# When the latent input tiles are asked for at the start of a two-layer hybrid backbone on eight cores

## The chip, the cores and the metric

The kernel runs on all 8 NeuronCores of one Trainium2 chip, one batch sample per core, with no traffic between the cores. The metric is the device time in microseconds (us) of the slowest core. Below, PE is the matmul engine, ACT the activation engine, DVE the vector engine, POOL the GpSimd engine and SP the sync engine, which in this kernel only issues transfers. Each core has 16 DMA engines.

## The reference, cut to what matters

Each sample has 2048 latent tokens and 256 context tokens of width 1024. Each of two layers begins with an adaLN modulation: a matrix product of the conditioning vector with `w_mod` gives shifts and scales, the tokens are RMS-normed, scaled and shifted, and the result goes through one wide input projection `w_in` whose columns feed four mixers and their gates.

```python
def adaln(cvec, w_mod, b_mod):
    m = jax.nn.silu(cvec) @ w_mod + b_mod
    return m.reshape(cvec.shape[0], 6, D_MODEL)
...
    for l in range(DEPTH):
        m_lat = adaln(c, w_mod[l], b_mod[l])
        m_ctx = adaln(c_ctx[None], w_mod[l], b_mod[l])
        ...
        hc = modulate(rmsnorm(cx, norm1[l]), m_ctx[:, 0], m_ctx[:, 1])
        ...
        hl = modulate(rmsnorm(lat, norm1[l]), m_lat[:, 0], m_lat[:, 1])
        zl = hl @ w_in[l]
        kl, vl = kv_heads(zl[..., OFF_K:OFF_SC], k_gain)
        lat = lat + m_lat[:, 2][:, None, :] * token_mixers(zl, kl, vl, *mixer_params, rope, (kc, vc))
        hf = modulate(rmsnorm(lat, norm2[l]), m_lat[:, 3], m_lat[:, 4])
        lat = lat + m_lat[:, 5][:, None, :] * conv_ffn(hf, w_up[l], w_conv_ffn[l], w_down[l])
```

Attention, a 2-D Fourier mixer, a short convolution, pooling, the gated sum and the ConvFFN follow. The change lies in the first 80 us, before any of these.

## The kernel before, in words

Tokens lie along the free dimension, in five tiles: tile 0 is the context (256 columns), tiles 1 to 4 are the latents (512 columns each). A latent tile comes in as two transfers of 1 MB (halves of the 1024 channels), the context tile as two of 0.5 MB. They are issued by SP on its own queue, ahead of some tables (rotary cosines, Fourier matrices).

Weights come through a ring of seven slots, in blocks of 256 columns that POOL issues on another queue; a block is read as 32-bit floats and lands as 512 KB of bf16. The first eleven blocks are modulation blocks 0 to 7 of layer 0 (`wmod`; shift and scale of the first norm), then `win` block 0 (the K and V columns), `win` block 1 (the Fourier columns) and `win` block 2. The first seven are issued at once; block 7 waits until PE is done with block 0, and the three `win` blocks until it is done with blocks 1, 2 and 3.

Every engine's program is a fixed list, run in order, with semaphore waits between the engines. In the opening of layer 0 these lists read:

- PE (`tensor_program`): modulation blocks 0 and 1, the sum of squares of tile 0; blocks 2 and 3, the sum of tile 1; blocks 4 and 5, the sum of tile 2; blocks 6 and 7; then K, V and Fourier projections of tile 0 (`kvf`), the sum of tile 3, `kvf` of tile 1, the sum of tile 4, `kvf` of tiles 2 to 4. All matmuls stand on the helper's line 735.
- ACT (`scalar_program`): the squares of tiles 0, 1 and 2 (line 1098) with the reciprocal roots between them (lines 1102 and 1105); then the shift of tile 0 (line 1119), the squares of tile 3, the shift of tile 1, the squares of tile 4, and only then `kvf` of tile 0, whose first instruction is a square for the K norm (line 1126).
- DVE (`vector_program`): the bias of each modulation block (line 1305), the scale vectors once all eight are there (line 1316), then the scaling of tile 0, 1, ... (line 1341).
- SP (`sync_program`): a table of small parameters, a table of constants, the two halves of the context, the eight latent halves, then two rotary tables, the two small Fourier tables and the first large one, and further tables when their buffers are free. Before the change SP waits once among the latent halves: the fifth one, the first of tile 3, is not issued until modulation block 6 has landed.

A wait in SP's list therefore holds back everything that stands behind it in that list.

Of the kernel before, what the change touches and what calls it, by code (L numbers as in the profile page):

```python
# [204 lines left out]
class Book:  # L205
# [10 lines left out]
    def up(self, sem, *names, frees=(), step=1):  # L216
        n = self.level.get(sem.name, 0) + step
        self.level[sem.name] = n
        for k in names:
            self.stands[k] = (sem.name, n)  # L220
        for k in frees:
            self.ends.setdefault(k, []).append((sem.name, n))
        return sem, step

    def at(self, *name):
        return [self.first.stands[name]] if self.first else []

    def free(self, *names):
        return [x for k in names if k is not None for x in self.first.ends[k]] if self.first else []
# [59 lines left out]
def segs_of(l):  # L289
    return ["lat"] if l == DEPTH - 1 else ["ctx", "lat"]  # L290
# [93 lines left out]
def dft_steps(seg):  # L384

    return [(0, 0), (0, 1)] if seg == "ctx" else [(kt, i) for kt in range(2) for i in range(8)]
# [125 lines left out]
def build_once(first):  # L512
    nc = bass.Bass("TRN2", target_bir_lowering=False, dynamic_dma_scratch_size=4096)
    book = Book(first)
    at, free, up = book.at, book.free, book.up
# [20 lines left out]
    with contextlib.ExitStack() as es:  # L536
# [73 lines left out]
        def mh2_at(name):  # L610
            i = mhp.slot[name]
            return mreg[:, i:i + 2, :]
# [41 lines left out]
        def krope_at(l, ti):  # L654
            o = CB_BAND + 1280 * krp.slot[("krope", l, ti)]
            return cbt[:, o:o + 1024].rearrange("p (a b) -> p a b", a=2)
# [1133 lines left out]
        def sync_program(e):  # L1790
            sp = Queue(e, sems)

            def krope(l, ti):
                n = ("krope", l, ti)
                sp.wait_ge(free(*krp.prior[n]))
                e.dma_start(out=krope_at(l, ti), in_=rope_d[ti - 1]).then_inc(*up(krope_in[krp.slot[n]], n, step=16))

            def dft(l, seg, kt, i):
                n = ("dft", l, seg, kt, i)
                sp.wait_ge(free(*mhp.prior[n]))  # L1800
                if seg == "ctx":
                    e.dma_start(out=mh2_at(n)[:, :, 0:256], in_=dftc_d[i]).then_inc(*up(mh_in[mhp.slot[n] // 2], n, step=16))
                else:
                    e.dma_start(out=mh2_at(n), in_=dftl_d[kt, i]).then_inc(*up(mh_in[mhp.slot[n] // 2], n, step=16))

            e.dma_start(out=smalls[:, :], in_=smalls_d[:, :]).then_inc(*up(sm_in, ("smalls",), step=16))
            e.dma_start(out=cbt[:, 0:CB_BAND], in_=cb_d[:, 0:CB_BAND]).then_inc(*up(cb_in, ("cb",), step=16))
            for ti in range(5):
                if ti == 3:
                    sp.wait_ge(at("wmod", 0, 6))  # L1810
                for h in range(2):
                    dst = cxT[:, 4 * h:4 * h + 4, :] if ti == 0 else latT[:, ti - 1, 4 * h:4 * h + 4, :]
                    src = ctx_d[:, 4 * h:4 * h + 4, :] if ti == 0 else x_d[ti - 1, :, 4 * h:4 * h + 4, :]
                    e.dma_start(out=dst, in_=src).then_inc(*up(x_in[2 * ti + h], ("x", ti, h), step=16))
            for l in range(DEPTH):
                if l:
                    sp.wait_ge(free(("rope", l - 1, 4)), at("ob", l - 1, 7, 4, 7))
                krope(l, 1)
                krope(l, 2)
                if l:  # L1820
                    sp.wait_ge(at("dp", l - 1, len(GROUPS) - 1, 4, 7))
                steps = [(seg, kt, i) for seg in segs_of(l) for kt, i in dft_steps(seg)]
                for st in steps[:3]:
                    dft(l, *st)
                krope(l, 3)
                krope(l, 4)
                for st in steps[3:]:
                    dft(l, *st)
                sp.wait_ge(free(("krope", l, 3), ("krope", l, 4)))
                e.dma_start(out=cbt[:, CB_BAND:NCB], in_=cb_d[:, CB_BAND:NCB]).then_inc(*up(band_in, ("band", l), step=16))  # L1830
                sp.wait_ge(at("pb", l, 1, 16))
                for ti in range(1, 5):
                    n = ("rope", l, ti)
                    sp.wait_ge(free(*rop.prior[n]))
                    e.dma_start(out=ropeq, in_=rope_d[ti - 1]).then_inc(*up(rope_in, n, step=16))
            for ti in range(1, 5):
                for h in range(2):
                    sp.wait_ge(at("nt", DEPTH, 0, ti, 4 * h + 3))
                    e.dma_start(out=out_d[ti - 1, :, 4 * h:4 * h + 4, :], in_=latT[:, ti - 1, 4 * h:4 * h + 4, :]).then_inc(
                        *up(out_in[h], ("out", ti, h), step=16))  # L1840
            sp.wait_ge(at("out", 4, 0), at("out", 4, 1))

        with nc.Block() as block:
            @block.tensor
            def _(e):
                tensor_program(e)

            @block.scalar
            def _(e):
                scalar_program(e)  # L1850

            @block.vector
            def _(e):
                vector_program(e)

            @block.gpsimd
            def _(e):
                gpsimd_program(e)

            @block.sync  # L1860
            def _(e):
                sync_program(e)
# [28 lines left out]
```

## Time and profile before

| | |
|---|---|
| median of 3 runs | 2941.98 us (2941.2 to 3258.05) |
| the profiled execution | 2939.79 us, span of its slowest core 2938.2 us |
| spans of the eight cores | 2916.3 to 2938.2 us |
| PE busy | 2688.1 us, 91% of the span |
| DVE, ACT, POOL busy | 62%, 49%, 16% |
| DMA, whole span | 129.72 MB, mean 44 GB/s |

The profiled execution lies 2.2 us under the median, and 1.6 us of it lie around the span of its slowest core. The long run of the three, 3258.05 us, is a disturbed one. The change concerns the first 80 us alone, where PE is mostly idle and the DMA engines are full, so averages over the span say little about it.

### The profile page before, as it was taken

What the parts mean: (1) busy time and instruction counts of PE and PEld (TensorE: products, weight loads), DVE (VectorE), ACT (ScalarE), POOL (GpSimd) and SP (SyncE); (2) the same over time, 40 slices, a digit from 0 to 9 for tenths busy, and PEclk for the clock granted to TensorE, in tenths of its full rate; (3) what the DMA queues carried; (4) which work ended last, traced back from release to release, by engine and by line L of the source; (5) the groups of instructions that cost most, each with busy time, mean ns of one, the idle gap of its engine ahead of it and who ended that gap; (6) DMA issues with size and microseconds to landing.
All of it is one profiled execution on the core that took longest, in us unless ns stands there. A gap on an engine that the chain in (4) does not pass through costs nothing.

```text
span 2938.2 us, 43384 instructions; the slowest of 8 cores (2916.3 to 2938.2 us)
## 1 busy us (share of the span) xinstructions
PE 2688.1 (91%) x13884; PEld 1211.8 (41%) x13884; DVE 1830.6 (62%) x2473; ACT 1434.3 (49%) x2056; POOL 469.3 (16%) x507
## 2 busy tenths in 40 slices
PE   2798999899999899999987989999999989999995
PEld 1354333245454354555443342222444433444441
DVE  1424565545545598888886135554444568888897
ACT  4537989822224642333247259999222265333233
POOL 0101211134333200000001001111344330000000
PEclk8899999999999999999997789999999999999996
DMA  9423443021211410222102200000222123022202
GB/s 229 89 47 59 77 83 62 15 45 27 46 20 27 72 29 1 44 44 44 30 8 42 68 9 4 4 4 15 46 46 45 27 34 60 1 43 44 44 15 115
DMA packets 42105, 129.72 MB, mean 44 GB/s; under 512 B 4512, under 2 KB 5536, under 8 KB 39840
## 3 DMA queue, kind: packets, MB, share of 16 engines
q0 software_dynamic: 31264, 94.52, 19.9%
q1 hardware_dynamic: 10624, 32.44, 3.3%
q8 instruction: 121, 1.98, 0.3%
q14 instruction: 96, 0.79, 0.1%
HBM read 213.05 MB, written 8.39 MB: 75 GB/s over the span
## 4 chain that ended last, share of the span: by engine, by line
PE 82%; ACT 5%; DVE 5%; DMA 3%; issue 3%; POOL 1%; DVEq 0%; SPq 0%; ACTq 0%; POOLq 0%
PE ps L735 82%; ACT mreg L1230 2%; DMA ring<-wmod 1%; DVE tf L1492 1%; DMA mreg<-dftl 1%; DMA latT<-x 1%; ACT hT L1119 1%; ACT hT L1247 1%; DVE latT L1334 0%; ACT hT L1098 0%; DVE big L1553 0%; ACT mreg L1098 0%; ACT L1102 0%; DVE KTt L1611 0%; DVE rs L1499 0%
## 5 line engine op out<-in xcount | busy, mean ns | idle before, releaser
L735 PE MATMUL ps<-hT,ring 128*128 128x512 bf16 (+1 forms) x6416 | 1456.5, 373 | 25.0 <-ACT hT L1247 7.6
L735 PEld LDWEIGHTS ps<-hT,ring 128*128 128x128 bf16 x6416 | 632.7, 99 | 728.6 <-issue 95.1
L1230 ACT ACTIVATE mreg<-ps 128x1024 bf16<-128x1024 f32 (+1 forms) x584 | 562.3, 1024 | 59.9 <-PE ps L735 47.8
L1240 ACT ACTIVATE tb<-ps 128x512 bf16<-128x512 f32 (+1 forms) x288 | 164.4, 572 | 485.5 <-PE ps L735 474.2
L1131 ACT ACTIVATE pbuf<-ps 128x512 bf16<-128x512 f32 (+1 forms) x396 | 219.8, 569 | 369.2 <-PE ps L735 292.1
L735 PE MATMUL ps<-mreg,VA 128*128 128x512 bf16 (+1 forms) x1168 | 358.8, 385 | 33.5 <-DVE tf L1492 33.1
L1388 DVE SCALAR_TENSOR_TENSOR latT<-ps,vecs,latT 128x512 f32<-128x512 f32 x384 | 281.7, 745 | 81.1 <-PE ps L735 80.5
L1543 DVE TENSOR_TENSOR tf<-ps,tb 128x512 f32<-128x512 f32 (+1 forms) x216 | 142.7, 661 | 281.5 <-ACT tb L1240 111.1
L735 PE MATMUL ps<-big,KTt 64*128 64x512 bf16 (+1 forms) x1168 | 228.9, 387 | 35.7 <-ACT mreg L1230 27.6
L735 PE MATMUL ps<-big,mreg 128*128 128x512 bf16 (+1 forms) x864 | 232.9, 380 | 23.1 <-DVE big L1617 23.1
L1715 POOL TENSOR_TENSOR rs<-rs,tf 128x512 f32<-128x512 f32 (+1 forms) x144 | 173.5, 1205 | 385.4 <-DVE tf L1543 384.6
L1270 ACT ACTIVATE big<-big 128x1280 bf16<-128x1280 bf16 (+1 forms) x88 | 97.7, 1111 | 252.0 <-DVE big L1611 251.9
L735 PE MATMUL ps<-big,VA 128*128 128x512 bf16 (+1 forms) x720 | 197.0, 366 | 0.2 <-DVE big L1617 0.2
L735 PE MATMUL ps<-big,cbt 128*128 128x512 bf16 (+1 forms) x608 | 165.2, 377 | 8.4 <-DVE latT L1388 8.4
L1534 DVE SCALAR_TENSOR_TENSOR latT<-ps,vecs,latT 128x512 f32<-128x512 f32 x256 | 172.0, 741 | 0.4 <-PE ps L735 0.2
L735 PEld LDWEIGHTS ps<-big,KTt 64*128 64x128 bf16 x1168 | 59.4, 93 | 204.3 <-issue 200.5
L735 PEld LDWEIGHTS ps<-mreg,VA 128*128 128x128 bf16 x1168 | 69.1, 97 | 176.9 <-issue 176.4
L735 PEld LDWEIGHTS ps<-big,mreg 128*128 128x128 bf16 x864 | 86.5, 100 | 122.0 <-issue 42.1
L1686 POOL TENSOR_TENSOR tb<-tf 128x512 bf16<-128x512 f32 (+1 forms) x36 | 40.7, 1131 | 550.4 <-DVE tf L1457 527.0
L1131 ACT ACTIVATE big<-ps 128x512 bf16<-128x512 f32 (+3 forms) x145 | 71.8, 535 | 114.3 <-PE ps L735 76.3
L1606 DVE SCALAR_TENSOR_TENSOR big<-pbuf,smalls_sb,big 128x1281 bf16<-128x1281 bf16 (+1 forms) x88 | 118.8, 1350 | 8.1 <-DVE big L1601 0.5
L1606 DVE SCALAR_TENSOR_TENSOR KTt<-pbuf,smalls_sb,KTt 128x1281 bf16<-128x1281 bf16 (+1 forms) x88 | 118.6, 1347 | 4.6
(112 smaller groups left out, 2552.2 us busy)
## 6 DMA issues: line engine op xcount, KB each, us to landing
ring<-wmod POOLq DMA_DIRECT2D x48, 512.0 KB, 6.7
ring<-win POOLq DMA_DIRECT2D x48, 512.0 KB, 7.3
ring<-wup POOLq DMA_DIRECT2D x44, 512.0 KB, 11.2
latT<-x SPq DMA_DIRECT2D x8, 1024.0 KB, 22.2
mreg<-dftl SPq DMA_DIRECT2D x32, 256.0 KB, 3.1
out<-latT SPq DMA_DIRECT2D x8, 1024.0 KB, 4.0
mreg<-wdn POOLq DMA_DIRECT2D x24, 256.0 KB, 8.4
cbt<-wbr POOLq DMA_DIRECT2D x16, 320.0 KB, 11.1
```

What stands on the lines that cost most here:

```text
L735: ins = e.matmul(out, a, b, start=start and i == 0, stop=stop and i == n - 1)
L1119: e.activation(out=hT[:, k, cols(ti)], in_=nt1_at(k, CW[ti]), func=AF.Identity, bias=vecs[:, l, 0 if ti else 1, 1, k:k + 1]).then_inc(*up( ...
L1131: e.activation(out=out, in_=in_, func=AF.Identity, **kw).then_inc(*up(evac_done, name, frees=[pname]))
L1230: e.activation(out=mh2_at(n)[:, :, 0:W], in_=ps[:, b0:b0 + 2, 0:W], func=AF.Exp, scale=0.125).then_inc(*up(exp_done, n, frees=[("s", l, pi ...
L1240: e.activation(out=tb_at(n, CW[ti]), in_=bank("g", l, c, ti, i)[:, 0:CW[ti]], func=AF.Sigmoid).then_inc(*up(gate_done, n, frees=[("g", l, ...
L1270: e.activation(out=hid(j)[:, c], in_=hid(j)[:, c], func=AF.Silu).then_inc(*up(silu_done, ("sl", l, j, p)))
L1388: e.scalar_tensor_tensor(r, bank("dp", l, g, ti, dch)[:, 0:CW[ti]], vecs[:, l, 0 if ti else 1, 5, dch:dch + 1], r, ALU.mult, ALU.add).then ...
L1534: e.scalar_tensor_tensor(r, bank("ob", l, c, ti, dch)[:, 0:CW[ti]], vecs[:, l, s, 2, dch:dch + 1], r, ALU.mult, ALU.add).then_inc(*up(res_ ...
L1543: e.tensor_tensor(out, bank("bo", l, c, ti, i)[:, 0:W], tb_at(("gt", l, c, ti, i), W), ALU.mult).then_inc(*up(mul_done, ("gb", l, c, ti, i ...
L1606: e.scalar_tensor_tensor(dst[:, a1:b], u[:, a1 - 1:b - 1], smalls[:, o:o + 1], dst[:, a1:b], ALU.mult, ALU.add).then_inc(*up(conv_done, (" ...
L1686: e.tensor_tensor(tb_at(("hsq", h), W), qc, qc, ALU.mult).then_inc(*up(sum_done, ("hsq", h), frees=[("qc", h)]))
L1715: e.tensor_tensor(acc, acc, t2, ALU.add).then_inc(*up(sum_done, ("ga", l, c, ti, i), frees=[("t2", l, c, ti, i)]))
```

## The change: what it does

One line's condition in SP's list becomes three. SP now waits for modulation block 2 to land before it issues latent tile 1, for modulation block 6 before tile 2, and for `win` block 1 (the Fourier columns, issued right behind the K and V columns in block 0) before tiles 3 and 4. The context tile is still issued at once. No transfer is added, removed or resized, and the compute engines' programs stay as they are.

```diff
             for ti in range(5):
-                if ti == 3:
-                    sp.wait_ge(at("wmod", 0, 6))
+                if ti in (1, 2, 3):
+                    sp.wait_ge(at(*(("wmod", 0, 2), ("wmod", 0, 6), ("win", 0, 1))[ti - 1]))
                 for h in range(2):
                     dst = cxT[:, 4 * h:4 * h + 4, :] if ti == 0 else latT[:, ti - 1, 4 * h:4 * h + 4, :]
                     src = ctx_d[:, 4 * h:4 * h + 4, :] if ti == 0 else x_d[ti - 1, :, 4 * h:4 * h + 4, :]
```

SP, at the start of its program, where `latT<-x` is a half of a latent tile, `ring_in2` the landing of ring slot 2 (first modulation block 2, later `win` block 1) and `ring_in6` that of slot 6 (modulation block 6):

```order
 L1807 DMA cbt<-cb 128x898
 L1814 DMA cxT<-ctx 128x1024 x2
-L1814 DMA latT<-x 128x2048 x4
+L1814 DMA latT<-x 128x2048 [waits ring_in2]
+L1814 DMA latT<-x 128x2048
 L1814 DMA latT<-x 128x2048 [waits ring_in6]
+L1814 DMA latT<-x 128x2048
+L1814 DMA latT<-x 128x2048 [waits ring_in2]
 L1814 DMA latT<-x 128x2048 x3
 L1796 DMA cbt<-rope 128x1024 x2
```

What waited for block 6 was tile 3; now tile 2 does, tile 1 waits for block 2, and tiles 3 and 4, with the tables behind them, for the second filling of slot 2.

PE, from the sum of squares of tile 2 to the first projection, in the changed kernel (`sq_done` is ACT's square, `ring_in6` and `ring_in0` are modulation blocks 6 and 7, `hT,ring` is the K projection of tile 0):

```order
L735 MATMUL ps<-scb,ring 128x2 [waits ring_in5]
L735 MATMUL ps<-scb,ring 128x2 x15
L735 MATMUL ps<-hT,cbt 128x512 [waits vec_done,sq_done]
L735 MATMUL ps<-hT,cbt 128x512 [waits sq_done] x7
L735 MATMUL ps<-scb,ring 128x2 [waits vec_done,ring_in6]
L735 MATMUL ps<-scb,ring 128x2 x15
L735 MATMUL ps<-scb,ring 128x2 [waits rstd_done,ring_in0]
L735 MATMUL ps<-scb,ring 128x2 x15
L735 MATMUL ps<-hT,ring 128x256 [waits vec_done,ring_in1,evac_done]
```

Nothing moved here: modulation blocks 6 and 7 stand behind the sum of tile 2, as before. The same holds of ACT, whose rows for the shift of tile 0, tile 3, the shift of tile 1 and tile 4 are (`x_in6` to `x_in9` are the four halves of tiles 3 and 4):

```order
L1119 ACTIVATE hT<-big,vecs 128x256 [waits norm_done] x8
L1098 ACTIVATE hT<-latT 128x512 [waits x_in6]
L1098 ACTIVATE hT<-latT 128x512 x3
L1098 ACTIVATE hT<-latT 128x512 [waits x_in7]
L1098 ACTIVATE hT<-latT 128x512 x3
L1119 ACTIVATE hT<-big,vecs 128x512 [waits norm_done] x8
L1098 ACTIVATE hT<-latT 128x512 [waits x_in8]
L1098 ACTIVATE hT<-latT 128x512 x3
L1098 ACTIVATE hT<-latT 128x512 [waits x_in9]
L1098 ACTIVATE hT<-latT 128x512 x3
```

These too stand in the same order before and after the change.

## Rows read from the trace of the kernel before

**Rows 1.** The profile's page, its first line: the span.
```profile
span 2938.2 us, 43384 instructions; the slowest of 8 cores (2916.3 to 2938.2 us)
```

**Rows 2.** Busy time by stretch: length, engines, PE clock, DMA share, GB/s.
```profile
20.00:30.00 10.00, 0.88 (x29) 0.84 (x29) 0.35 (x2) 2.19 (x4) 1.05 (x2) 1.00 0.99 244
...
60.00:70.00 10.00, 3.42 (x16) 2.11 (x14) 2.74 (x4) 8.73 (x16) 0.00 (x0) 0.67 0.99 287
```

**Rows 3.** Timeline, PE's modulation blocks 1, 2, 5, 6, 7: start, length, operation, wait.
```profile
17.57 0.56 PE L735 MATMUL ps<-scb,ring 128*128 128x2 bf16 x16 [3.68 <-DMA ring<-wmod]
...
23.42 0.57 PE L735 MATMUL ps<-scb,ring 128*128 128x2 bf16 x16 [3.41 <-DMA ring<-wmod]
...
42.14 0.56 PE L735 MATMUL ps<-scb,ring 128*128 128x2 bf16 x16 [5.25 <-DMA ring<-wmod]
...
45.93 0.60 PE L735 MATMUL ps<-scb,ring 128*128 128x2 bf16 x16
...
48.66 0.54 PE L735 MATMUL ps<-scb,ring 128*128 128x2 bf16 x16 [2.12 <-DMA ring<-wmod]
```

**Rows 4.** Timeline, ACT: squares (L1098), shifts (L1119), first square of `kvf` (L1126).
```profile
30.59 2.19 ACT L1098 ACTIVATE hT<-latT 128x512 bf16<-128x512 f32 x4 [4.03 <-DMA latT<-x]
...
42.76 2.19 ACT L1098 ACTIVATE hT<-latT 128x512 bf16<-128x512 f32 x4 [3.71 <-DMA latT<-x]
...
51.03 0.91 ACT L1119 ACTIVATE hT<-big,vecs 128x256 bf16<-128x256 f32 x2 [3.38 <-DVE big L1341]
52.12 2.50 ACT L1119 ACTIVATE hT<-big,vecs 128x256 bf16<-128x256 f32 x6 [0.19 <-DVE big L1341]
...
57.13 2.19 ACT L1098 ACTIVATE hT<-latT 128x512 bf16<-128x512 f32 x4 [2.50 <-DMA latT<-x]
...
61.27 2.19 ACT L1098 ACTIVATE hT<-latT 128x512 bf16<-128x512 f32 x4 [1.95 <-DMA latT<-x]
63.36 4.99 ACT L1119 ACTIVATE hT<-big,vecs 128x512 bf16<-128x512 f32 x8
...
68.26 2.17 ACT L1098 ACTIVATE hT<-latT 128x512 bf16<-128x512 f32 x4
70.99 2.19 ACT L1098 ACTIVATE hT<-latT 128x512 bf16<-128x512 f32 x4 [0.56 <-DMA latT<-x]
73.09 0.36 ACT L1126 ACTIVATE tb<-ps 128x256 bf16<-128x256 f32 x1
```

**Rows 5.** Chain of waits in order of time: start, length, what.
```profile
4.82 40.25 DMA ring<-wmod
...
45.15 0.33 SPq L1814
...
47.80 23.11 DMA latT<-x
```

**Rows 6.** Timeline, the PE instruction that releases the stage, and its wait.
```profile
73.59 0.37 PE L735 MATMUL ps<-tb,cbt 128*128 128x256 bf16 x1 [10.17 <-ACT tb L1126]
```

**Rows 7.** Cores: span and mean granted clock of PE.
```profile
core 0: 2937.3 us, clock 0.965
...
core 2: 2921.1 us, clock 0.974
...
core 5: 2938.2 us, clock 0.959
...
core 7: 2925.5 us, clock 0.969
```

**Rows 8.** Two stretches of core 0, columns as in rows 2.
```profile
160.00:200.00 40.00, 40.00 (x170) 18.33 (x169) 9.35 (x8) 11.04 (x21) 1.06 (x2) 0.81 0.16 27
1600.00:1700.00 100.00, 85.09 (x440) 39.84 (x441) 26.67 (x35) 35.64 (x66) 5.87 (x7) 0.95 0.27 65
```

**Rows 9.** The same two stretches of core 5.
```profile
160.00:200.00 40.00, 40.00 (x207) 20.07 (x206) 9.35 (x8) 13.02 (x26) 1.06 (x2) 1.00 0.16 27
1600.00:1700.00 100.00, 91.99 (x407) 41.04 (x408) 21.75 (x26) 27.41 (x50) 4.09 (x5) 0.79 0.23 57
```

## The prediction, made before the changed kernel ran

> **What bounds the kernel now.** I read the span first [rows 1]: 2938.2 us, in an execution timed at 2939.79 us. The change touches only the first 80 us of it, so the second view is the busy time by stretch. From 20 to 30 us, as from 60 to 70, the DMA share is 0.99 while PE works 0.88 and 3.42 us of ten [rows 2]. The opening is a transfer stage: its bytes, latent tiles on SP's queue and weight blocks on POOL's, share 16 full engines. The third view, the chain of waits, says which byte comes last: modulation block 6 until 4.82 + 40.25 = 45.07 us, then SP, which issues tile 3 at 45.15, then a latent half until 47.80 + 23.11 = 70.91 [rows 5]. The timelines show what that holds up. ACT squares this last half at 70.99 and only then, at 73.09, makes the square that the K norm of tile 0 needs [rows 4]; PE has stood 10.17 us for it when it goes on at 73.59 [rows 6]. From there on PE, ACT and DVE run in a fixed order. So **the moment that ends the stage is 73.09**, and every delay of it is passed on to the end of the program.
>
> Two chains meet in that moment. One is the landing of tile 4's last half plus 2.19 us for its four squares. The other is ACT's own list: shift of tile 0 from 51.03 to 54.62 (52.12 + 2.50), squares of tile 3 in two halves at 57.13 and 61.27, shift of tile 1 from 63.36, squares of tile 4 from 68.26 [rows 4]. Before, both arrive almost together: ACT waited 0.56 us for the last half.
>
> **Prices of the transfers.** From the landing of block 5 (PE starts it at 42.14) to that of block 7 (48.66), hardly anything but two ring blocks moved: 6.52 / 2 = 3.26 us of all engines for a block [rows 3]. From block 2 (23.42) to block 5, with latents in the other queue, three blocks took 18.72 us, 6.24 each, and two latent halves (30.59 to 42.76) took 12.17 us [rows 3, 4]. In 12.17 us 1.95 blocks passed, 6.36 us of engine time, which leaves 2.9 us for a half. These are estimates from these rows.
>
> How a latent tile fares that is asked for late, with the ring's queue already long, tile 3 shows: issued at 45.15, its halves were there by 57.13 and 61.27, 12.0 and 16.1 us later [rows 4, 5]. In these 16.1 us the ring moved block 7 and both first `win` blocks, 3 x 3.26 = 9.8, and the two halves are 5.8: 15.6 of 16.1. The older queue went first and the halves got the rest.
>
> **The change, part by part.** No byte is added, and the ring's queue is never empty before tile 3 is asked for, so the engines have no reason to stand idle; what changes is the order of arrival.
>
> (a) Tile 1 behind block 2. Block 1 is there at 17.57 as before [rows 3], since only the context competes with it. Block 2 then has the engines to itself: 17.57 + 3.26 = 20.8, not 23.42. Tile 1 is asked for there and costs 5.8 us; at tile 3's price it is in 16 us later, at 37, where its second half was there by 30.59 [rows 4]. PE holds blocks 4 and 5 behind its sum, and neither is urgent.
>
> (b) Tile 2 behind block 6. Four blocks and tile 1 after 20.8: 20.8 + 13.0 + 5.8 = 39.6, where block 6 took until 45.07. So the weights do come 5.5 us earlier. But the second half of tile 2, there by 42.76 before [rows 4], is only asked for at 39.6, and at tile 3's price of 16.1 us it lands at 55.7. In PE's list blocks 6 and 7 stand behind the sum of tile 2, so having them early is worth nothing: the scale vectors need them, and they need tile 2. From the end of tile 2's squares to block 6 it took 45.93 - (42.76 + 2.19) = 0.98, the block 0.60, and from the start of block 7 to the first shift 51.03 - 48.66 = 2.37 [rows 3, 4]. So the shift of tile 0 begins at 55.7 + 2.19 + 0.98 + 0.60 + 2.37 = 61.8, not 51.03. A wait for block 7 is replaced by a wait for tile 2, which is later. This is the term that carries the sum.
>
> (c) Tiles 3 and 4 behind the second `win` block. That lands when block 7, two `win` blocks and tile 2 have passed: 39.6 + 9.8 + 5.8 = 55.2. In the queue against it only the third `win` block is left, so tile 3 is complete by 55.2 + 3.3 + 5.8 = 64.3 and tile 4 by 70.1, practically the 70.9 of before: the same bytes through the same full engines. SP's rotary and Fourier tables behind tile 4 keep their place at the end, and their users stand behind the moment in question, so I cost them at nothing; if they came over 6 us later than tile 4, the rotation of tile 1 would wait.
>
> (d) The sum. ACT: shift of tile 0 from 61.8 to 65.4 (3.59), squares of tile 3 to 69.8 (4.38; landed by 64.3), shift of tile 1 to 74.7 (63.36 to 68.26 is 4.90), squares of tile 4 to 79.0 (2.17 + 2.19), where before it was 73.1 [rows 4]. **The stage ends 5.9 us later, say 6.** Nothing behind it has slack: PE was already the one that waited. Against the profiled execution this gives 2939.8 + 6 = 2945.8 us; the median of the runs shown lies 2.2 us above that execution, so 2941.98 + 6 = **2948 us**.
>
> Bounds of the one unknown, the landing of tile 2's second half. Above: all four ring blocks pass first, 39.6 + 13.0 + 5.8 = 58.4, 2.7 us later than taken, and the stage ends 8.6 us late. Below: the two queues take equal turns from the moment of asking, as between 30 and 43 us, 39.6 + 12.2 = 51.8; the shift of tile 0 then ends at 61.5, but the squares of tile 3's second half start no earlier than 64.3, so ACT is through at 64.3 + 2.2 + 4.9 + 4.4 = 75.8, 2.7 us late. I take 55.7 because tile 3's case is the nearest: a tile asked for alone, with blocks queued ahead. A gain is excluded here unless tile 4 lands sooner than 70.9, which takes fewer bytes or faster engines, and the change brings neither.
>
> The Trainium skill speaks for the lower bound: "DMA: Bandwidth & Descriptors", section "Queues, rings and completion order", has each engine take turns between the queues with work, a packet at a time. By that rule the sum would be 2.7 us. It agrees with the 6.24 and 12.17 / 2 us between 30 and 43 us [rows 3, 4], and not with tile 3's first 12.0 us.
>
> **The rivals.**
>
> *Equal turns.* As just worked out: +2.7 us, 2944.7. For it speaks the stretch with both queues busy, against it tile 3.
>
> *Hidden.* If the earlier weights let tile 2 pass at nearly full rate (landing by 50), and tile 3 comes by 61 as before, only tile 4's landing counts: no change, 2942. For it: the end of the transfers does not move. Against it: tile 3 is asked for 10 us later than before.
>
> *A slower clock on one core, twice.* The spans of the cores differ by more than all this: 2937.3 and 2938.2 for cores 0 and 5, 2921.1 and 2925.5 for cores 2 and 7 [rows 7]. Core 0 has a granted clock of 0.81 from 160 to 200 us, where core 5 has 1.00; from 1600 to 1700 core 5 has 0.79 and core 0 0.95 [rows 8, 9]. That is less than the full 2.4 GHz while PE was busy all of 40 us and most of 100; each slow core met one such stretch, and 2937.3 - 2921.1 = 16 us is its price. If the shift of 6 us puts both on one core, it is slower by 22: 2964. It decides at the second stretch. Nothing in the profile says that 6 us are enough to move it.
>
> *The clock the other way.* If no core meets such a stretch, the slowest is like core 7: 2941.98 - (2938.2 - 2925.5) + 6 = 2935, faster than before.
>
> That the change does nothing is excluded: SP's list of before has no wait ahead of tiles 1 and 2, and tile 3 was asked for at 45.15 [rows 5], ahead of all `win` blocks, which stand behind block 7 and its landing at 48.66 [rows 3].
>
> **How the numbers follow.** My forecast, 2948 with 2945 to 2951 of its own, 0.50; equal turns 0.20; hidden 0.08; the clock twice 0.09; the clock the other way 0.13. The range takes in all but the clock twice and some of what runs scatter: 2933 to 2957. Two per cent, about what a measurement of this kernel can tell from no change, is 59 us, ten times the sum; only a clock stretch far longer than those shown would do that: slower by over 2% 0.02, faster 0.01, within 0.97.
>
> **What would show it.** In the changed profile: block 2 starts on PE near 21; the fourth pair of squares, tile 2's second half, waits for its transfer until about 56; blocks 6 and 7 run back to back behind the sum of tile 2 without a wait for the ring; the first shift is near 62; ACT has no wait for tile 4; the K norm's square of tile 0 stands near 79. I am wrong on (b) if that first shift comes before 55; wrong on (c) if ACT still waits at tile 4, or tile 4 lands after 74 because the engines had gaps; and wrong on the whole if the K norm's square moves by 6 us and the span does not.

## The result: 2962.57 us, against 2942.92 for the kernel before

| | kernel before | changed kernel |
|---|---|---|
| median of nine runs, us | 2942.92 | 2962.57 |
| undisturbed runs, us | 2940.3 to 2951.6 | 2948.6 to 2964.8 |
| ratio of the undisturbed runs | | 1.0055 [1.0037, 1.0074] |
| profiled execution: time / span, us | 2939.79 / 2938.2 | 2957.9 / 2956.3 |
| K norm's square of tile 0 in it, us | 73.09 | 77.36 |

Some executions, here and below, have one die more than 1% longer than the other; they are left out of every ratio, and dies longer than 2975 us out of every count. The loss, 0.0055 x 2943 = 16 us, is clear of the scatter of these runs, and under 2%. It holds for these runs, whose chip is not on record: measured again on chips 14, 7 and 5, below, the same change cost 0.13 to 0.28%. My range ended at 2957.

The opening comes first. These are PE's rows of the changed kernel (timeline, core 5: start, length, operation, wait); they answer to [rows 3, 6].

```profile
19.98 0.56 PE L735 MATMUL ps<-scb,ring 128*128 128x2 bf16 x16
23.17 0.57 PE L735 MATMUL ps<-scb,ring 128*128 128x2 bf16 x16 [2.62 <-DMA ring<-wmod]
...
40.48 1.03 PE L735 MATMUL ps<-scb,ring 128*128 128x2 bf16 x32
...
57.79 1.03 PE L735 MATMUL ps<-scb,ring 128*128 128x2 bf16 x32
...
77.87 0.37 PE L735 MATMUL ps<-tb,cbt 128*128 128x256 bf16 x1 [7.67 <-ACT tb L1126]
```

Block 2 runs at 19.98, straight behind the sum of the context and without a wait; at 23.17, where block 2 ran before, block 3 runs. Blocks 4 and 5 stand together at 40.48, blocks 6 and 7 together at 57.79: weights that lie there and wait for a latent tile. ACT's timeline, the answer to [rows 4], says for which.

```profile
32.11 2.19 ACT L1098 ACTIVATE hT<-latT 128x512 bf16<-128x512 f32 x4 [12.64 <-DMA latT<-x]
37.77 2.19 ACT L1098 ACTIVATE hT<-latT 128x512 bf16<-128x512 f32 x4 [3.47 <-DMA latT<-x]
...
50.81 2.19 ACT L1098 ACTIVATE hT<-latT 128x512 bf16<-128x512 f32 x4 [8.57 <-DMA latT<-x]
55.08 2.19 ACT L1098 ACTIVATE hT<-latT 128x512 bf16<-128x512 f32 x4 [2.08 <-DMA latT<-x]
...
60.66 0.91 ACT L1119 ACTIVATE hT<-big,vecs 128x256 bf16<-128x256 f32 x2 [0.80 <-DVE big L1341]
...
64.15 4.25 ACT L1098 ACTIVATE hT<-latT 128x512 bf16<-128x512 f32 x8
68.31 4.99 ACT L1119 ACTIVATE hT<-big,vecs 128x512 bf16<-128x512 f32 x8
73.21 4.25 ACT L1098 ACTIVATE hT<-latT 128x512 bf16<-128x512 f32 x8
77.36 0.36 ACT L1126 ACTIVATE tb<-ps 128x256 bf16<-128x256 f32 x1
```

ACT waits for both halves of tile 2 and from 60.66 on for no transfer at all: eight squares of tile 3 in one row, eight of tile 4. The chain of waits (start, length, what; it answers to [rows 5]) now runs over tile 2, where it ran over a half landing at 70.91.

```profile
4.82 33.85 DMA ring<-wmod
38.73 0.33 SPq L1814
39.10 15.90 DMA latT<-x
```

The opening ends 4.3 us later than before. That leaves about 12 of 16 us, and they are not in the first 80 us. The view of the cores shows where to look [rows 7].

```profile
span 2956.3 us, 43386 instructions; the slowest of 8 cores (2938.1 to 2956.3 us)
```

```profile
core 0: 2942.3 us, clock 0.965
...
core 4: 2953.3 us, clock 0.957
core 5: 2956.3 us, clock 0.956
core 6: 2938.1 us, clock 0.965
```

The busy times of the two stretches of [rows 8, 9], in the changed kernel's cores 0, 5 and 6 in this order (length, PE, PEld, DVE, ACT, POOL, granted clock, DMA share, GB/s):

```profile
160.00:200.00 40.00, 39.79 (x219) 20.56 (x223) 11.84 (x13) 12.74 (x26) 1.06 (x2) 1.00 0.17 27
1600.00:1700.00 100.00, 89.48 (x377) 38.67 (x382) 20.84 (x27) 30.36 (x55) 4.09 (x5) 0.79 0.25 57
...
160.00:200.00 40.00, 40.00 (x180) 18.65 (x178) 10.42 (x13) 8.32 (x15) 0.53 (x1) 0.79 0.08 14
1600.00:1700.00 100.00, 88.45 (x417) 39.25 (x415) 30.33 (x42) 36.36 (x64) 5.87 (x7) 0.78 0.29 69
...
160.00:200.00 40.00, 39.73 (x167) 18.64 (x169) 10.41 (x12) 8.32 (x15) 0.61 (x2) 0.79 0.08 14
1600.00:1700.00 100.00, 83.34 (x426) 38.71 (x433) 31.25 (x43) 40.73 (x73) 5.87 (x7) 0.95 0.27 65
```

A granted clock near 0.8, between the two levels of 1.2 and 2.4 GHz, fell on cores 0 and 5 of the kernel before, in one stretch each. Here core 0 has it in the second stretch, core 6 in the first, and **core 5 in both**. Over the eight cores, the first stretch fell on cores 0 and 1 before and now on cores 2 to 7; the second on 4 and 5 before, and now on 0, 1, 4 and 5. The slowest cores are those that met both.

What a stretch costs can be read from the moment at which DVE begins to scale the context of layer 1 (line 1341), which lies behind the first stretch and ahead of the second. Core 5, before and then after:

```profile
1534.52 3.26 DVE L1341 SCALAR_TENSOR_TENSOR big<-cxT,vecs,pbuf 128x256 f32<-128x256 f32 x8 [3.19 <-ACT pbuf L1105]
...
1553.27 3.26 DVE L1341 SCALAR_TENSOR_TENSOR big<-cxT,vecs,pbuf 128x256 f32<-128x256 f32 x8 [3.19 <-ACT pbuf L1105]
```

Layer 1 begins 18.8 us later, and from there to the end of the span both executions take the same time, 1403.7 and 1403.0 us. Of the 18.8 us the opening is 4.3, and 14.5 are the first stretch, which core 5 did not meet before. Core 0 shows the reverse: it met the first stretch before and not now, and begins layer 1 at 1537.20 instead of 1546.58, 9.4 us earlier in spite of the later opening; behind that, where it now meets the second stretch, it needs 14.4 us more. By the same sums over all cores that changed, a stretch cost 14 to 21 us.

The spans of the unprofiled runs say the same without a clock. One undisturbed run has 2945.7, 2940.9, 2923.1, 2917.6, 2945.1, 2942.1, 2961.0 and 2959.0 for cores 0 to 7: three levels, 2920, 2943 and 2960, always shared by a pair of cores (0 and 1, 2 and 3, and so on). A pair meets no stretch, one or two, and each costs 17 to 23 us. The kernel's time is that of the worst pair. Before, six of the seven undisturbed times lie between 2940.3 and 2944.8, where one stretch puts them; the seventh, 2951.6, lies between two levels, and the spans of its cores are not on record. Of the changed kernel's seven, six lie between 2957.9 and 2964.8, where two put them. With the 4.3 us of the opening and one stretch more, at the 16 us that the prediction took, the sum is 2942 + 4.3 + 16 = 2962.

### The profile page after: what moved, and what is told of

Read it like the earlier page. It is cut to its first block, busy times and chain, and to the rows that moved or that the text cites. A ratio compares the mean times of both kernels' runs of the same rounds, so it can differ in the third digit from the quotient of the medians.

```text
span 2956.3 us, 43386 instructions; the slowest of 8 cores (2938.1 to 2956.3 us)
## 1 busy us (share of the span) xinstructions
PE 2704.3 (91%) x13884; PEld 1217.1 (41%) x13884; DVE 1830.3 (62%) x2473; ACT 1433.6 (48%) x2056; POOL 468.8 (16%) x507
## 4 chain that ended last, share of the span: by engine, by line
PE 82%; ACT 6%; DVE 5%; issue 3%; DMA 3%; POOL 1%; DVEq 0%; ACTq 0%; SPq 0%; POOLq 0%
PE ps L735 82%; ACT mreg L1230 2%; DVE tf L1492 1%; DMA ring<-wmod 1%; DMA mreg<-dftl 1%; ACT hT L1119 1%; ACT hT L1247 1%; ACT hT L1098 1%; DMA latT<-x 1%; DVE latT L1334 0%; DVE big L1553 0%; ACT mreg L1098 0%; ACT L1102 0%; DVE big L1341 0%; DVE KTt L1611 0%
## 6 DMA issues: line engine op xcount, KB each, us to landing
ring<-wup POOLq DMA_DIRECT2D x44, 512.0 KB, 11.2
```

## Experiments: the opening, one condition at a time

Two theories had to be told apart. By the first, the 16 us come from the opening, passed on or enlarged behind it. By the second, the opening costs some 4 us, and the rest is the number of slow-clock stretches that the worst pair meets. In the counts below, a pair of cores in one run is a *pair-run*; its level (near 2921, 2940 or 2958 us, moved by the kernel's own delay) gives its number of stretches. Pairs of one run are not independent, so these counts are rougher than their size suggests. The clocks bear the levels out: in the six profiled executions of the first runs and of chip 14, each of the 24 pairs has the level that its clocks from 160 to 200 and from 1600 to 1700 us give, and in those on chips 5 and 7 no clock in these windows is under 0.91.

The first four kernels ran on chip 5. There the kernel before turned out to need 2926.7 us, not 2942: no stretch in 160 pair-runs, its unchanged copy included. So these four measure the opening by itself.

**The kernel before, unchanged.**

> The kernel before, unchanged, once more, for the spans of its eight cores in several runs. Theory A (the change adds about 4 us to the opening, and the rest of the loss comes from stretches at a granted clock of 0.81 that hit a core twice more often with it): spans lie at about 2920 to 2930 us for a core without such a stretch and 2935 to 2942 with one, hardly any core above 2950, medians near 2942. Rival B (the stretches fall by chance, and the nine runs of the change only had bad luck): some runs have cores at 2950 to 2958 here too, as many as one run in three.

Measured: 0.9995 [0.9985, 1.0004].

**Tile 1 alone behind block 2**, the rest as before:

```diff
-                if ti == 3:
-                    sp.wait_ge(at("wmod", 0, 6))
+                if ti in (1, 3):
+                    sp.wait_ge(at("wmod", 0, 2 if ti == 1 else 6))
```

> Only the new wait of tile 1 (behind modulation block 2); tile 3 waits for block 6 as before, tile 2 follows tile 1. Theory A: tile 2's second half lands near 50 us, the first shift on ACT starts near 55 (before 51.0, change 60.7), the K norm's square of tile 0 starts within 1 us of 73 (before 73.1, change 77.4), since tile 4's landing near 71 sets it; time as before, 2940 to 2945. Rival C (any later latent tile costs its delay): the K norm's square at 77 or later.

Measured: 0.9999 [0.9989, 1.0010].

**Tile 2 alone behind block 6** (tiles 3 and 4 follow it in SP's list):

```diff
-                if ti == 3:
+                if ti == 2:
                     sp.wait_ge(at("wmod", 0, 6))
```

> Only tile 2 behind modulation block 6, tiles 3 and 4 directly behind it in the queue, tile 1 at once. Theory A: the first shift starts at 60 to 61 us and the K norm's square of tile 0 at 77 to 78, the whole 4.3 us of the change, although tiles 3 and 4 come early and no wait for the win block is there. Time: 2946 if no core has two slow stretches, about 2960 if the later start of the dense work is what brings them. Rival C (the wait behind the win block carries the delay): K norm's square at 73 to 74, time as before.

Measured: 1.0012 [1.0001, 1.0023].

**Tiles 3 and 4 alone behind the second `win` block:**

```diff
                 if ti == 3:
-                    sp.wait_ge(at("wmod", 0, 6))
+                    sp.wait_ge(at("win", 0, 1))
```

> Only tiles 3 and 4 behind win block 1 (instead of modulation block 6 for tile 3); tiles 1 and 2 at once as before. Theory A: the first shift at 51 us as before, tile 3's second half lands near 64 (before 61.3), the K norm's square of tile 0 at 75 to 76, 2 to 3 us late; time 2944 to 2946 if no core has two slow stretches. Rival C: the K norm's square at 77 or later, as with the change.

Measured: 1.0027 [1.0004, 1.0050]; in two of its ten undisturbed runs, 2957.87 and 2942.66, one die as a whole was longer. Without these two the median is 2930.0, against 2926.7 for the kernel before.

ACT's rows (timeline, core 5) of the last half of tile 2 or 3, the first shift's second part (the row with x6) and the K norm's square. The unchanged kernel has:

```profile
52.48 2.51 ACT L1119 ACTIVATE hT<-big,vecs 128x256 bf16<-128x256 f32 x6 [0.18 <-DVE big L1341]
...
73.87 0.36 ACT L1126 ACTIVATE tb<-ps 128x256 bf16<-128x256 f32 x1
```

Tile 1 alone:

```profile
51.11 2.19 ACT L1098 ACTIVATE hT<-latT 128x512 bf16<-128x512 f32 x4 [4.52 <-DMA latT<-x]
...
57.80 2.51 ACT L1119 ACTIVATE hT<-big,vecs 128x256 bf16<-128x256 f32 x6 [0.19 <-DVE big L1341]
...
73.56 0.36 ACT L1126 ACTIVATE tb<-ps 128x256 bf16<-128x256 f32 x1
```

Tile 2 alone:

```profile
55.23 2.19 ACT L1098 ACTIVATE hT<-latT 128x512 bf16<-128x512 f32 x4 [2.13 <-DMA latT<-x]
...
61.91 2.51 ACT L1119 ACTIVATE hT<-big,vecs 128x256 bf16<-128x256 f32 x6 [0.17 <-DVE big L1341]
...
77.55 0.36 ACT L1126 ACTIVATE tb<-ps 128x256 bf16<-128x256 f32 x1
```

Tiles 3 and 4 alone:

```profile
51.91 2.51 ACT L1119 ACTIVATE hT<-big,vecs 128x256 bf16<-128x256 f32 x6 [0.18 <-DVE big L1341]
62.42 2.19 ACT L1098 ACTIVATE hT<-latT 128x512 bf16<-128x512 f32 x4 [8.00 <-DMA latT<-x]
65.54 2.19 ACT L1098 ACTIVATE hT<-latT 128x512 bf16<-128x512 f32 x4 [0.93 <-DMA latT<-x]
...
76.70 0.36 ACT L1126 ACTIVATE tb<-ps 128x256 bf16<-128x256 f32 x1
```

Tile 1 alone moves the shift by 5.3 us and the end of the stage by nothing: the shift eats into time that ACT would otherwise wait for tiles 3 and 4. Tile 2 alone moves the shift by 9.4 us and the end by 3.7, which is nearly the whole 4.3 of the full change. Tiles 3 and 4 alone end the stage 2.8 us late by another road, a wait of 8.00 us of ACT behind the shift. The two delays don't add, since they are two ways to the same end: with tile 2 late as well, tile 3 is there before ACT asks for it. The first theory falls with this: where no stretch falls, no part of the change loses more than 0.3%, and none moves the K norm's square by more than 3.7 us.

## Experiments: what brings the slow stretches

The theory for the next runs was that the stretches depend on how PE comes out of its idle time ahead of the K norm of tile 0 (10.17 us before [rows 6], 7.67 in the changed kernel): a shorter pause, or a denser start behind it, makes them likelier. Its rivals: the stretches hang on the moment of the K norm alone, or they are the chip's and no kernel's.

**The changed kernel again**, on chips 14, 7 and 5:

> The change once more, for the spans of its eight cores beside as many runs of the kernel before on the same chip. Theory A (the change itself costs the 4.3 us of the opening; the 16 us more of the first measurement were stretches at a granted clock of 0.81, two on one core): where the kernel before has no such stretch (spans 2913 to 2927 us), the change is at 1.0012 to 1.0018 of it, 3.5 to 5 us slower. Rival D (the change brings the slow stretches): cores of the change at 2935 us and above in at least every third run here too, the kernel before in none.

> The change a third time, to count slow stretches per pair of cores (0 and 1, 2 and 3, 4 and 5, 6 and 7) beside the kernel before on the same chip. Theory E (PE's idle time ahead of its first dense work decides: 7 to 8.5 us with the change, 10 to 13 before): on a chip where the kernel before has stretches (0.1 to 0.4 per pair), the change has about twice as many or more. Rival F (only the chip and chance decide): the same number for both. On a chip where neither has any, the change is 3.5 to 5 us slower and nothing more.

> The change again, for the count of slow stretches per pair of cores beside the kernel before. Theory E (PE's idle time ahead of its first dense work decides how often): where the kernel before has 0.05 or more per pair, the change has at least twice that; where it has none, 0 to 0.1 and 4 us more time. Rival F (chip and chance): the same count as before.

**A pure delay.** In front of the K norm's square ACT makes ten squares more, one behind the other, into a scratch tile that nothing reads; PE then waits longer. The same edit was made to the kernel before (twice) and to the changed kernel (twice):

```diff
                         if ti in (0, 1):
                             squares(0, 0, ti + 3)
+                        if ti == 1:
+                            for i in range(10):
+                                act.wait_ge(at("idle", i - 1) if i else at("x", 4, 1))
+                                e.activation(out=idle[:, :], in_=latT[:, 3, 7, 0:256], func=AF.Square).then_inc(
+                                    *up(evac_done, ("idle", i)))
                         if ti:
                             kvf(0, ti - 1)
```

> The kernel before with its transfers untouched, and ten extra squares of 0.33 us, each waiting for the one ahead, on ACT between the squares of tile 4 and the K norm of tile 0: about 4.3 us of pure delay at the moment that ends the opening. Theory A: the K norm's square of tile 0 starts at 77 to 78 and the time rises by as much, 3.5 to 5 us, like the change. Rival: if the delay were taken up later (waits on the Fourier tables behind it), the time stays within 1.5 us of before.

> The kernel before with the pure delay on ACT once more, PE idle for 15 to 18 us: theory E: fewer slow stretches than the kernel before (0.07 against 0.22 per pair on the chip where both ran), and 3.5 to 5 us more time than before where neither has one. Rival F: as many as before.

> The change with the ten extra squares ahead of the K norm of tile 0 (4.3 us), so that PE stands idle about 12 to 13 us ahead of its first dense work, as long as in the kernel before. Theory E: slow stretches fall to the count of the kernel before or below it, so that in spite of 8.5 us of delay in the opening the median is at or below that of the change where that has many. Rival S (the cores start their dense work at the same moment with the change, all fed by ACT's fixed list, and that brings the stretches): as many as with the change, and the time 4 us above it. Rival F: as many as before and with the change, all three alike.

> The change with 4.3 us more of idle time: theory E: at most the count of the kernel before, below that of the change if that has any; about 8.5 us above the kernel before where neither has stretches. Rival S (cores starting together): the count of the change.

**PE kept busy.** In the kernel before, PE repeats the K projection of tile 0 eight times into a bank that nothing reads, in its idle time ahead of the K norm:

```diff
+                if l == 0 and ti == 0:
+                    bk = claim("warm")
+                    w = ring8(("win", 0, 0))
+                    for _ in range(8):
+                        ins = mm(bk[:, 0:256], [(w[:, k, 0:128], hT[:, k, cols(0)]) for k in range(8)])
+                    ins.then_inc(*up(acc_done, ("warm",), frees=[("warm",)]))
                 head("k", l, 0, ti)
```

> The kernel before with 64 extra matmuls (the K projection of tile 0 eight times over, into a PSUM bank that nobody reads) where PE stood idle ahead of the K norm of tile 0: 7 to 14 us of work instead of 10 to 13 us of waiting, transfers and lists else unchanged. Theory E: slow stretches at least twice as many as in the kernel before, like the new lists (0.8 to 1.0 per pair), median 5 to 20 us above before; without any stretch the time is within 2 us of before. Rivals S and F: as many stretches as before.

> The kernel before with 64 extra matmuls in PE's idle time: theory E: stretches more often than in the kernel before (3 pairs of 42 against none of 104 on the last chip), as often as with the change or more. Rivals S and F: as in the kernel before.

**New lists.** On PE, modulation blocks 6 and 7 go ahead of the sum of tile 2, and the sums of tiles 3 and 4 behind the `kvf` of tiles 1 and 2. On ACT, the shifts of tiles 0 and 1 go ahead of the squares of tile 2, and the squares of tiles 3 and 4 behind the `kvf` of tiles 0 and 1. So the K norm of tile 0 waits for tiles 1 and 2, and no longer for tiles 3 and 4. This was done once with the transfers of before, and twice with those of the change. PE's part:

```diff
-                    for ti in range(3):
+                    for ti in range(2):
                         mod_block(0, 2 * ti)
                         mod_block(0, 2 * ti + 1)
                         sums(0, 0, ti)
-                    mod_block(0, 6)
-                    mod_block(0, 7)
+                    for blk in range(4, 8):
+                        mod_block(0, blk)
+                    sums(0, 0, 2)
                     for ti in range(5):
                         kvf(0, ti)
-                        if ti < 2:
-                            sums(0, 0, ti + 3)
+                        if ti in (1, 2):
+                            sums(0, 0, ti + 2)
```

> The transfers of the kernel before, but the lists of PE and ACT put in another order: modulation blocks 6 and 7 ahead of the sum of tile 2 on PE; on ACT the shifts of tiles 0 and 1 ahead of the squares of tile 2, and the K norm of tile 0 ahead of the squares of tiles 3 and 4. Theory A (the fixed lists, not the bytes, set the end of the opening): the K norm's square of tile 0 starts near 64 us instead of 73, and the time falls by some 9 us. Rival (tile 4's landing near 71 sets it): within 2 us of before.

> The same new lists with the transfers of the change. Theory A: modulation block 7, there near 43 us instead of 48.7, is used at once; the first shift starts near 46, the K norm's square of tile 0 near 60, and the time falls by some 14 us against the kernel before, 5 more than the new lists with the old transfers. Rival (asking late costs what it cost, whatever the lists): 4 us slower than the new lists with the old transfers.

> New lists of PE and ACT with the transfers of the change: theory E: stretches in 0.3 or more of the pairs even where the kernel before has none, and a time of 4 to 6 us below the kernel before in runs without any; rival: no stretches where the kernel before has none, median 4 to 6 us below it.

What was measured. "Pair-runs" are those with no, one and two stretches; "unmet" is the median span of pairs that met none, whose difference to the kernel before is the opening's own cost.

| kernel | chip | ratio | pair-runs 0/1/2 | unmet, us |
|---|---|---|---|---|
| before | 14 | | 66/14/2 | 2920.3 |
| changed | 14 | 1.0013 [0.9976, 1.0050] | 22/15/1 | 2924.6 |
| before, delayed | 14 | two undisturbed runs: 2933.13, 2946.75 | 13/1/0 | 2925.7 |
| new lists, transfers of before | 14 | 1.0056 [1.0021, 1.0090] | 9/27/8 | 2923.0 |
| new lists, transfers of the change | 14 | 1.0039 [1.0001, 1.0076] | 11/24/5 | 2916.2 |
| before | 7 | | 104/0/0 | 2922.6 |
| changed | 7 | 1.0013 [1.0002, 1.0025] | 38/0/2 | 2926.9 |
| changed, delayed | 7 | 1.0025 [1.0011, 1.0039] | 42/0/0 | 2931.9 |
| before, PE kept busy | 7 | 1.0016 [0.9993, 1.0039] | 37/5/0 | 2923.6 |
| before, delayed | 7 | 1.0012 [1.0000, 1.0024] | 40/0/0 | 2927.5 |
| before | 5 | | 118/0/0 | 2923.1 |
| changed | 5 | 1.0028 [1.0013, 1.0044] | 39/1/0 | 2927.8 |
| changed, delayed | 5 | 1.0028 [1.0017, 1.0039] | 40/0/0 | 2932.1 |
| before, PE kept busy | 5 | 1.0005 [0.9995, 1.0016] | 40/0/0 | 2922.4 |
| new lists, transfers of the change | 5 | 0.9991 [0.9981, 1.0001] | 42/0/2 | 2919.0 |

First, **the opening passes through one to one**. Where a pair meets no stretch, the changed kernel needs 4.3, 4.3 and 4.7 us more on the three chips, as much as the K norm's square moved. The delay shows it with a known size. ACT's timeline of the delayed kernel before (chip 14, core 5):

```profile
73.07 4.97 ACT L1183 ACTIVATE idle<-latT 128x256 bf16<-128x256 f32 x10
77.95 0.37 ACT L1127 ACTIVATE tb<-ps 128x256 bf16<-128x256 f32 x1
```

The 4.9 us come back as 4.9 on chip 7 (2927.5 against 2922.6) and 5.4 on chip 14. With the delay on top of the change it is 9 us.

Second, **the stretches belong to chip and opening both**. The kernel before met none in 382 pair-runs on chips 5 and 7, and on chip 14 it met them in 16 of 82; so the chip decides whether there are many. On chip 14 the same transfers of before with new lists of PE and ACT met them in 35 of 44, beside the same runs of before; so the opening matters as well. The busy times of that kernel's cores 0 and 5, in this order:

```profile
160.00:200.00 40.00, 39.64 (x185) 19.14 (x189) 11.73 (x13) 8.52 (x16) 1.07 (x2) 0.81 0.08 14
1600.00:1700.00 100.00, 82.17 (x429) 39.11 (x437) 29.10 (x39) 39.60 (x72) 5.89 (x7) 0.97 0.26 65
...
160.00:200.00 40.00, 40.00 (x168) 18.68 (x169) 10.46 (x12) 8.32 (x15) 0.84 (x2) 0.79 0.08 14
1600.00:1700.00 100.00, 83.62 (x441) 39.40 (x439) 30.91 (x42) 40.82 (x74) 5.87 (x7) 0.97 0.27 65
```

All eight cores have the first stretch in this execution, none the second. I had expected these lists to save 9 us. PE's timeline of core 5 shows why they don't, even where no stretch falls (unmet 2923.0 against 2920.3):

```profile
70.04 0.27 PE L735 MATMUL ps<-tb,cbt 128*128 128x256 bf16 x1
...
82.54 0.59 PE L735 MATMUL ps<-tb,cbt 128*128 128x512 bf16 x1 [5.26 <-ACT tb L1127]
...
98.59 0.59 PE L735 MATMUL ps<-tb,cbt 128*128 128x512 bf16 x1 [3.25 <-ACT tb L1127]
```

The K norm of tile 0 comes at 70.04 without a wait, but the next two now stand behind ACT's squares and shift of a later tile, and wait for it. The changed kernel met stretches in 16 of 38, twice the rate of before; but only one of its pair-runs has two, and its ratio on that chip, whose interval holds 1, doesn't prove a loss. So the 16 us of the first runs were not found again, and that the change itself brings the stretches is suggested by these counts, not shown.

Third, **how the opening brings them is open**. For the idle time speaks, weakly, the delayed kernel before on chip 14, with 1 of 14 pair-runs; the other 122 pair-runs of delayed kernels, without any, lie on chips where the kernel before met none either. The kernel whose PE was kept busy has five pair-runs at a slow level on chip 7, where before had none in 104. Its PE, in the timeline of core 5, works through most of the pause:

```profile
60.75 10.61 PE L735 MATMUL ps<-hT,ring 128*128 128x256 bf16 x80 [1.14 <-DMA ring<-win]
76.06 0.37 PE L735 MATMUL ps<-tb,cbt 128*128 128x256 bf16 x1 [4.70 <-ACT tb L1132]
```

But four of the five are dies that are long in all four cores, which may be of another kind; only one is a single pair, and the same kernel met none on chip 5, where the changed kernel met one in 40. The two long runs of the kernel with tiles 3 and 4 alone on chip 5, whose PE is idle for 15 to 17 us, are such dies too, and so are the pair-runs with two in the table on chips 7 and 5. Against the idle time speak the new lists themselves: in them PE stands 11.32 us ahead of the sum of tile 2 (with the transfers of before, core 5), no less than the 10.17 us of the kernel before, and they met the most stretches. It pauses again ahead of the K norms of tiles 1 and 2; whether these pauses matter, no run shows. The moment of the K norm doesn't seem to decide alone, though the runs are few: the delayed kernel before reaches it at 78 us (77.95 above), the changed kernel at 77.48 on chip 14, and there the one met a stretch in 1 pair-run of 14, the other in 16 of 38. Whether the first runs were made on one of these chips is not on record.

Last, **a better version**: new lists with the transfers of the change. Its PE, on chip 5 (timeline, core 5), is at the K norm at 64.61 and has no wait right ahead of it:

```profile
55.43 2.14 PE L735 MATMUL ps<-hT,cbt 128*128 128x512 bf16 x4 [11.31 <-ACT hT L1099]
...
64.61 0.27 PE L735 MATMUL ps<-tb,cbt 128*128 128x256 bf16 x1
```

Where no stretch falls, it gains 4.1 us on the kernel before on chips 5 and 14 alike, and more than 8 on the changed one. I had expected 14. PE of core 2 on chip 14, which met no stretch in its execution, shows where the rest goes: it comes to the K norm of tile 0 at 62.39, 11.2 us ahead of the same core of the kernel before in the first runs (73.55), then waits 5.26 and 4.22 us at those of tiles 1 and 2, and is 4.6 us ahead at that of tile 4 (112.03 and 116.66). The first gain is mostly lost behind the squares and shifts that moved. As for the whole, the ratio on chip 5, 0.9991 [0.9981, 1.0001], just holds 1. On chip 14, with stretches in 29 of 40 pair-runs, it is 0.39% slower. So asking for the latent tiles later shortens the opening only if the engines' lists are moved too, and no chip showed a gain of the whole that is clear of the scatter.

## Why the prediction was wrong, step by step

- **(a) held.** Block 2 was there by 19.98 (20.8 forecast), tile 1 by 37.77 (37).
- **(b) held in its price, not in its reason.** Block 6 had landed by 38.67, where I had 39.6. The halves of tile 2, asked for then, were there 12.1 and 16.3 us after SP was free to ask, at 50.81 and 55.08; the price from tile 3 was 12.0 and 16.1. *Equal turns*, from the moment of asking on, had given 51.8 for the second half, 3.3 us too early: it fell. But "the older queue went first and the halves got the rest" is not what the traces show. A ring block alone moves at 0.524 MB / 3.26 us = 161 GB/s, and a block and a latent half in equal turns, by the estimates of the prediction, at 1.573 MB / 6.16 us = 255 GB/s. After tile 2 was asked for at 38.73, core 5 moved 152 to 201 GB/s until 43 us and 217 to 266 from 43 to 50; tile 3 of the kernel before, asked for at 45.15, shows the same, 127 to 193 GB/s until 50 and 262 to 279 from 50 to 54. The halves waited some 4 us, and then both queues moved. The Trainium skill's rule, in "DMA: Bandwidth & Descriptors", section "Queues, rings and completion order" (turns between the queues, a packet at a time), agrees with the rate from 43 us on, and not with the 4 us ahead of it. Why the halves wait, no run shows.
- **(c) held.** ACT waited neither for tile 3 nor for tile 4, and *hidden* fell with it: the end of the transfers no longer counted.
- **(d) was 1.6 us too long.** It had 5.9, the trace 4.3. Of this 0.6 us lie in the landing, 0.6 between that and the first shift (5.58 us instead of 6.14: PE had summed the first half of tile 2 by then, and came to block 6 in 2.71 us instead of 3.17), and 0.5 in ACT's list behind it: the squares of a tile took 4.16 (64.15 to 68.31) instead of 4.4, since they ran without a break. Its bounds, 2.7 to 8.6, held it.
- **The step that failed is the rival "a slower clock on one core, twice"**: "Nothing in the profile says that 6 us are enough to move it." I gave it 0.09, left it out of the range, and had it at nothing in the sum: 2942 + 6 keeps one stretch on the slowest core. The runs showed a second one there, worth 14 to 21 us by the traces and 17 to 23 by the spans. Its place and its price of 16 us were good; its chance was not. That 2964 came so close to 2962.57 is in part luck, since it takes 6 us for the opening, which was 4.3. I had read one execution, in which each slow core met one stretch, and took that for the rule; but which cores meet one changes from run to run, in pairs. Two of four pairs had met one in that execution. Had I taken each pair to meet each of the two stretches with a chance of its own, 1 in 4, independently, one pair has both 1 time in 16, and some pair of four has both about 1 time in 4. That alone is more than twice the 0.09, before the change makes anything worse. Six of seven undisturbed runs had a pair with both, far more than 1 in 4; whether the change brought that on, stays open.
- *The clock the other way* was real as well: on chips 5 and 7, where no pair of the kernel before met a stretch, the changed kernel ran at 2934.7 and 2933.5; I had 2935.

## What to carry to other kernels

Asking for a transfer later moves whoever stands behind it in an in-order list: here weights that came 6 us earlier lay waiting for a tile that came 12 us later, and only with new lists for PE and ACT did the order of arrival gain anything. Before the time of a program on eight cores is explained by its instructions, look at the span and the granted clock of each core: a stretch at 0.8 on one pair costs 14 to 23 us here, three times the edit's 4.3 or more. Compare the cores that met no stretch, and price the edit there.

## What the runs showed of the hardware

- The granted clock near 0.8 falls on pairs of cores: 0.81 and 0.79 on cores 2 to 7 of the changed kernel between 160 and 200 us, 1.00 on cores 0 and 1. It sets in some 4 us after PE, idle before and at 0.50, is back at full clock: 0.50 until 82 us, 1.00 from 83 to 87 and 0.81 from 88 on, by single microseconds, in core 5 of the changed kernel. Full clock alone doesn't bring it: core 5 of the new lists with the transfers of before runs at 1.00 from 68 to 80 us without it, falls to 0.50, and meets 0.81 from 94 us on, after it is back at 1.00. The changed kernel in steps of 5 us:

```profile
80.00:85.00 5.00, 5.00 (x36) 2.68 (x35) 3.75 (x6) 3.16 (x6) 0.00 (x0) 0.75 0.00 0
85.00:90.00 5.00, 5.00 (x31) 2.40 (x29) 2.79 (x5) 5.00 (x11) 0.00 (x0) 0.91 0.00 0
90.00:95.00 5.00, 5.00 (x32) 2.64 (x31) 3.42 (x6) 3.69 (x7) 1.78 (x2) 0.81 0.47 86
```

  It lasts until PE pauses near 250 us (0.82 from 240 to 250, 1.00 from 250 to 260). The Trainium skill, "TensorE: Matmul & The Clock Gate", "Seeing it yourself", tells of a current limiter that takes a whole die to 13/16 of the clock under dense matmuls on several of its cores. The 0.81 agrees with 13/16; that cores 0 and 1 kept 1.00 beside 2 and 3 of their die, with PE busy over 39 of the 40 us on all four, doesn't agree with a whole die.
- Bytes that are asked for late, while another queue keeps the engines full, come late by more than their turn: three times core 5 kept the rate of the ring alone, about 161 GB/s, for some 4 us behind the request (changed kernel: tile 1 from 19.92 to 24, tile 2 from 38.73 to 43; kernel before: tile 3 from 45.15 to 50), and rose to about 250 GB/s only then.
- Chips differ: the kernel before ran at 2926 to 2929 us on chips 5 and 7 and at 2942 on chip 14 and in the first runs, with 0 of 382 pair-runs slow on chips 5 and 7 and 16 of 82 on chip 14.
